# A gated linear recurrence and its feed-forward: the next head's first products among the last pieces of a head, scores and down stages in parts

## The edit

Mixer: the first nine products of the next head (query, forget gate, value) are put one by one between the pieces at the end of a head, and the copies out, activations and VectorE steps that go with them are moved along; the loop over heads is written out. EX gets a third buffer, which lies on KT, and the names LOGF, QDEC, KDEC, OB, OSQ, OSTD say which buffer holds what. A score takes only the later half of each block of queries (64 of 128 columns), goes to one bank, alternately 6 and 7, and is masked into SC in one operation. The bias of the gating is loaded to all 128 rows (bsB) and added by VectorE; its matmuls go. The scaling of the output is done in thirds, at the start of the next head. Feed-forward: the first tile of a down stage starts with the hidden tiles that are ready (`first_down_tile`), and an up stage waits third by third. Of most pieces only the new lines stand here.

```diff
+        EX.append(KT[:].rearrange("p n c -> p (n c)")[:, 0:T])
+        LOGF, QDEC, KDEC, OB, OSQ, OSTD = EX[0], EX[1], EX[2], V, EX[2], EX[1]
...
-            sp.dma_start(bsrow[:], a_b_s).then_inc(par_load, 16)
+            sp.dma_start(bsB[:], a_b_s.to_broadcast([P, HB, P])).then_inc(par_load, 16)
...
+            def raw_queries(h):
                 n = 18 * h
+                if h:
+                    act.wait_ge(x_ready, 9 * h - 1)
+                    act.wait_ge(lev_mm, 8 * h)
                 for c in range(3):
                     copy_out(c, n, Q)
                 act.wait_ge(d_ev, n + 6)
                 nc.scalar.activation(Q[:], Q[:], ACT.Silu).then_inc(q_act, 1)
+
+            def forgets(h):
...
+            def output_squares(h):
+
+                act.wait_ge(o_mm, h + 2)
+                for b, c in ((6, slice(0, 512)), (7, slice(512, SEQ)), (5, slice(SEQ, T))):
+                    nc.scalar.activation(OB[:, c], banks[b][:, 0:c.stop - c.start], ACT.Copy).then_inc(o_ev, 1)
+                act.wait_ge(o_ev, 3 * h + 3)
+                nc.scalar.activation(OSQ, OB[:], ACT.Square).then_inc(osq, 1)
...
+            def output_deviation(h):
                 for c in range(3):
-                    copy_out(c, n + 6, U)
-
+                    act.wait_ge(ms_mm, 3 * h + c + 1)
+                    nc.scalar.activation(OSTD[:, CH[c]], banks[3 + c][:, 0:CW], ACT.Sqrt, bias=epsrms[:],
+                                         scale=1.0 / P).then_inc(rms_std, 1)
...
+                    if i == 6:
+                        act.wait_ge(lev_mm, 8 * h + 5)
+                        nc.scalar.activation(QDEC[:], G[:], ACT.Exp).then_inc(exp_ready, 1)
+                    if i == 7:
+                        act.wait_ge(diff_ready, 8 * h + 8)
+                        nc.scalar.activation(KDEC, KDEC, ACT.Exp).then_inc(exp_ready, 1)
...
+                if h + 1 < HB:
+                    act.wait_ge(x_ready, 9 * h + 8)
+                    act.wait_ge(lev_mm, 8 * h + 8)
+                    copy_out(0, n + 18, Q)
...
+                if h + 1 < HB:
+                    forgets(h + 1)
+                output_squares(h)
+                if h + 1 < HB:
+                    values_out(h + 1, 0)
+                    state_stored(h)
+                    level_exp(h + 1, 0)
+                    output_deviation(h)
+                    values_out(h + 1, 1)
+                    values_out(h + 1, 2)
+                else:
+                    output_deviation(h)
+                    state_stored(h)
+
...
+                if i < 7:
+                    w = LEVELS[i]
+                    m = P // (2 * w)
+                    to = SC[:, 0:NP, :].rearrange("p n (m a w) -> p n m a w", a=2, w=w)[:, :, :, 1, :]
+                    late = mask.rearrange("p (m a w) -> p m a w", a=2, w=w)[:, :, 1, :]
+                    last = v.copy_predicated(to, late[:, None, :, :].to_broadcast([P, NP, m, w]),
+                                             banks[6 + i % 2][:].rearrange("p (n m w) -> p n m w", n=NP, w=w))
+                else:
+                    for b in range(2):
+                        last = v.copy_predicated(SC[:, 4 * b:4 * b + 4, :], mask[:, None, :].to_broadcast([P, 4, P]),
...
+            def decay_begun(h):
+
                 v.memset(SC[:], 0.0).then_inc(sc_zero, 1)
                 dve.wait_ge(f_ready, h + 1)
+                v.tensor_tensor_scan(G[:], resets[:], LOGF[:], 0.0, ALU.mult, ALU.add).then_inc(g_ready, 1)
+                dve.wait_ge(g_ready, h + 1)
+                diff(h, 0)
                 dve.wait_ge(q_act, h + 1)
                 dve.wait_ge(k_ready, h + 1)
+                decayed(h, 0)
+
+            def output_scaled(h):
+
+                for c in range(3):
+                    x = OB[:, CH[c]]
+                    dve.wait_ge(rms_std, 3 * h + c + 2)
+                    v.reciprocal(OSTD[:, CH[c]], OSTD[:, CH[c]]).then_inc(o_own, 1)
+                    dve.wait_ge(o_own, 6 * h + 2 * c + 1)
+                    v.scalar_tensor_tensor(out=x, in0=x, scalar=lbp[:, 12:13], in1=OSTD[:, CH[c]], op0=ALU.mult,
+                                           op1=ALU.mult).then_inc(o_own, 1)
+                    dve.wait_ge(o_own, 6 * h + 2 * c + 2)
+                    if c == 0:
+                        dve.wait_ge(sg_act, h + 1)
+                    v.tensor_tensor(R[:, h + HB, CH[c]], x, SGG[:, CH[c]], ALU.mult).then_inc(b_done, 1)
+
+            def mixer_head(h):
+                if h:
+                    output_scaled(h - 1)
+                turned(h, vi_tr, VB, vb_ready)
...
+                for b in range(2):
+                    r = R[:, h, 512 * b:512 * b + 512].rearrange("p (n t) -> p n t", n=4)
+                    v.tensor_tensor(r, banks[6 + b][:].rearrange("p (n t) -> p n t", n=4),
+                                    bsB[:, h:h + 1, :].to_broadcast([P, 4, P]), ALU.add).then_inc(a_psum, 1)
+                v.tensor_tensor(R[:, h, SEQ:T], banks[5][:, 256:256 + NS], bsS[:, h, :, :].rearrange("p n t -> p (n t)"),
+                                ALU.add).then_inc(a_psum, 1)
+                dve.wait_ge(a_psum, 3 * h + 3)
                 dve.wait_ge(u_act, h + 1)
+                v.tensor_tensor(R[:, h, :], R[:, h, :], U[:], ALU.mult).then_inc(a_done, 1)
+
+                if h + 1 < HB:
+                    keys_scaled(h + 1)
...
+                    if i < 7:
+                        late = right[:, c].rearrange("p (m a w) -> p m a w", a=2, w=LEVELS[i])[:, :, 1, :]
+                        last = t.matmul(banks[6 + i % 2][:, n * 64:n * 64 + 64], left[:, c], late, start=True, stop=True)
+                    else:
+                        last = t.matmul(banks[6 + n // 4][:, (n % 4) * P:(n % 4) * P + P], left[:, c], right[:, c], start=True, stop=True)
...
+            def unit(h, i):
+                j, c = divmod(i, 3)
+                if c == 0:
+                    pe.wait_ge(w_split, 12 * h + 2 * j + 5)
+                pe.wait_ge(d_ev, 18 * h + i + 1)
+                product(j % 2, KD, c, XH, XL)
...
+                following = (lambda i: unit(h + 1, i)) if h + 1 < HB else (lambda i: None)
+                pe.wait_ge(d_ev, 18 * h + 12)
+                if h:
+                    pe.wait_ge(rms_std, 3 * h + 1)
+                turn(U, 3, 5, P, vi_tr)
+                for i in range(9):
+                    unit(h, 9 + i)
+                    if i < 8:
+                        scores(h, i)
                 pe.wait_ge(x_ready, 9 * h + 9)
                 pe.wait_ge(vb_ready, 3 * h + 3)
+                pe.wait_ge(lev_read, 8 * h + 10)
+                turn(KDEC, 3, 5, P, kt_tr)
+                following(0)
                 pe.wait_ge(kt_ready, 3 * h + 3)
                 pe.wait_ge(v_act, h + 1)
                 turn(V, 6, 5, 0, v_tr)
                 for m in range(NP):
                     last = t.matmul(banks[3 + m // 4][:, (m % 4) * P:(m % 4) * P + P], KT[:, m, :], VB[:, m, :], start=True, stop=True)
                 last.then_inc(kv_mm, 1)
+                following(1)
+                following(2)
+                following(3)
                 pe.wait_ge(vt_ready, 2 * h + 2)
                 for m in range(NP):
+                    t.matmul(banks[6 + m // 4][:, (m % 4) * P:(m % 4) * P + P], VT[:, m, :], WT[:, h, :], start=True, stop=True)
+                t.matmul(banks[5][:, 256:256 + NS], VT[0:NS, NP, :], WS[:, h, :], start=True, stop=True).then_inc(sv_mm, 1)
+                following(4)
                 pe.wait_ge(vx_ready, h + 1)
                 pe.wait_ge(st_chain, 8 * h + 8)
@@ -1558,30 +1642,29 @@
                     last = t.matmul(banks[3 + b][:], KT[0:NS, NP, :], VX[:, 4 * b:4 * b + 4, :].rearrange("p n v -> p (n v)"),
                                     start=True, stop=True)
                 last.then_inc(skv_mm, 1)
+                following(5)
+                pe.wait_ge(a_psum, 3 * h + 3)
                 pe.wait_ge(s0_load, 16 * h + 16)
                 for m in range(NP):
                     to = banks[6 + m // 4][:, (m % 4) * P:(m % 4) * P + P]
                     t.matmul(to, VB[:, m, :], SC[:, m, :], start=True, stop=m == 0)
                     if m:
+                        t.matmul(to, SS[:, m - 1, :], QDEC[:, m * P:(m + 1) * P], start=False, stop=True)
                 t.matmul(banks[5][:, 0:NS], VB[0:NS, NP, :], SC[0:NS, NP, 0:NS], start=True, stop=False, skip_group_check=True)
                 for m in range(DEC):
+                    last = t.matmul(banks[5][:, DQ * m:DQ * m + DQ], S0[:, m, :], QDEC[:, SEQ + DQ * m:SEQ + DQ * m + DQ],
                                     start=False, stop=True, skip_group_check=True)
                 last.then_inc(o_mm, 1)
+                following(6)
+                output_mean_squares(h)
+                following(7)
+                following(8)
...
+            def first_down_tile(stage, kb, pairs):
+                pe.wait_ge(w_split, 2 * TB[stage] + 5)
+                pe.wait_ge(h_lo, 3 * pairs)
```

(21 more changed lines are left out.)

239 lines of the change are left out of this document (100 added, 139 removed).

## What the kernel has to compute

```python
def swiglu(h, wg, wu, wd):
    return (jax.nn.silu(h @ wg) * (h @ wu)) @ wd
...
    sv = jnp.einsum('hts,ncshd->ncthd', w.astype(vc.dtype), vc) + b_s.T[None, None, :, :, None]
    sv = sv.reshape(N, Lp, A_WIDTH)[:, :L]
    return u * sv, vh.reshape(N, L, A_WIDTH)
...
    def step(S, inp):
        qc, kc, vc, lf = inp
        G = jnp.cumsum(lf, axis=2)
        o_inter = jnp.einsum('nhtk,nhkv->nhtv', qc * jnp.exp(G), S)
        decay = jnp.exp(jnp.where(causal, G[:, :, :, None, :] - G[:, :, None, :, :], -jnp.inf))
        scores = jnp.einsum('nhtk,nhsk,nhtsk->nhts', qc, kc, decay)
        o_intra = jnp.einsum('nhts,nhsv->nhtv', scores, vc)
        G_last = G[:, :, -1:, :]
        S_new = jnp.exp(G_last[:, :, 0, :])[..., None] * S + jnp.einsum('nhsk,nhsv->nhkv', kc * jnp.exp(G_last - G), vc)
        return S_new, o_inter + o_intra
...
    u, v, bq, bf, bi, bg = jnp.split(h @ w_in, AB_SPLITS, axis=-1)
    a_out, a_v = chunk_gmlp(jax.nn.gelu(u), jax.nn.gelu(v), a_w_s, a_b_s, a_ln_g, a_ln_b)
...
    o = o * lax.rsqrt(jnp.mean(o * o, -1, keepdims=True) + RMS_EPS) * b_norm_g.astype(jnp.float32)
    o = (o.reshape(N, L, B_WIDTH) * jax.nn.silu(bg.astype(jnp.float32))).astype(h.dtype)
    y = jnp.concatenate([a_out, o], axis=-1) @ w_out
```

## Baseline

| | us |
|---|---|
| median of the runs | 3417.01 (3416.94 to 3417.04) |
| profiled execution | 3423.71 |
| its span | 3421.6 |
| TensorE busy | 3081.9 (90%) |
| VectorE, POOL, ScalarE busy | 1523.9, 929.8, 873.0 |
| mean granted clock of TensorE | 0.93 of full speed |

### One profiled run, no edit

One profiled execution on the slowest core, in us unless ns is written; L12 is line 12 of the kernel. 1 busy time (PEld: TensorE's weight loads), 2 busy tenths in 40 slices (PEclk: granted clock), 3 DMA queues, 4 the chain that ended last, 5 costly groups with the idle time before them and its releaser, 6 DMA issues.

```text
span 3421.6 us, 52739 instructions
## 1 busy us (share of the span) xinstructions
PE 3081.9 (90%) x20253; PEld 2836.6 (83%) x20253; DVE 1523.9 (45%) x1855; ACT 873.0 (26%) x1523; POOL 929.8 (27%) x461
## 2 busy tenths in 40 slices
PE   7888897789999999997988889888698999999997
PEld 6887886779999999996767777676497999999996
DVE  3554545662232221244665656656564333221236
ACT  3232321131101100105454554545403100110102
POOL 3211211224333333333111121111033333333331
PEclk9987987899999999998999999998799999999998
DMA  3110110101111111112334243332210111111111
GB/s 98 32 31 25 37 32 20 31 25 47 45 43 43 49 39 48 40 40 62 108 95 121 88 126 109 95 113 86 79 46 28 49 38 49 43 43 45 47 36 59
DMA packets 311748, 196.00 MB, mean 57 GB/s; under 512 B 12842, under 2 KB 309495, under 8 KB 311610
## 3 DMA queue, kind: packets, MB, share of 16 engines
q1 hardware_dynamic: 302522, 189.63, 18.6%
q10 hardware_dynamic: 9088, 4.52, 0.4%
HBM read 178.70 MB, written 15.40 MB: 57 GB/s over the span
## 4 chain that ended last, share of the span: by engine, by line
issue 52%; PE 20%; POOL 17%; DVE 6%; ACT 3%; DMA 1%; POOLq 1%; SPq 0%; DVEq 0%; ACTq 0%
POOL WH L564 9%; PE bank L1606 7%; POOL WL L567 6%; PE bank L1482 3%; PE bank L1741 2%; PE bank L1727 2%; DVE E L1243 2%; PE bank L1715 2%; PE bank L1652 1%; PE bank L1666 1%; DVE Z L1250 1%; DVE KTP L1268 1%; ACT E L797 1%; ACT E L799 1%; PE bank L1695 1%
## 5 line engine op out<-in xcount | busy, mean ns | idle before, releaser
L564 POOL TENSOR_TENSOR WH<-RAW,zero 128x1024 fp32r<-128x1024 f32 (+1 forms) x204 | 385.9, 1892 | 2350.3 <-PE bank L1482 1680.7
L1482 PE MATMUL bank<-XH,WH 128*128 128x352 f32 x2688 | 879.3, 327 | 42.3 <-POOL XL L613 22.9
L1482 PE MATMUL bank<-XH,WL 128*128 128x352 f32 x2688 | 868.7, 323 | 0.0
L1482 PE MATMUL bank<-XL,WH 128*128 128x352 f32 x2688 | 867.8, 323 | 0.0
L1482 PEld LDWEIGHTS bank<-XH,WH 128*128 128x128 f32 x2688 | 510.3, 190 | 50.2 <-issue 38.5
L1482 PE MATMUL bank<-HH,WH 128*128 128x352 f32 x1440 | 475.1, 330 | 60.2 <-DVE HL L1423 32.3
L567 POOL TENSOR_TENSOR WL<-RAW,WH 128x1024 fp32r<-128x1024 f32 (+1 forms) x204 | 514.1, 2520 | 16.0
L1482 PEld LDWEIGHTS bank<-XH,WL 128*128 128x128 f32 x2688 | 511.3, 190 | 0.0
L1482 PEld LDWEIGHTS bank<-XL,WH 128*128 128x128 f32 x2688 | 509.7, 190 | 0.0
L1482 PE MATMUL bank<-HH,WL 128*128 128x352 f32 x1440 | 468.2, 325 | 0.0
L1482 PE MATMUL bank<-HL,WH 128*128 128x352 f32 x1440 | 467.6, 325 | 0.0
(11 more groups left out here) (282 smaller groups left out, 3714.6 us busy)
## 6 DMA issues: line engine op xcount, KB each, us to landing
PG<-in_cache_k_dram SPq DMA_DIRECT2D x256, 128.0 KB, 2.3
PG<-in_cache_v_dram SPq DMA_DIRECT2D x256, 128.0 KB, 2.3
RAW<-in_ffn_w_gate_dram SPq DMA_DIRECT2D x44, 512.0 KB, 3.8
RAW<-in_ffn_w_up_dram SPq DMA_DIRECT2D x44, 512.0 KB, 3.8
RAW<-in_ffn_w_down_dram SPq DMA_DIRECT2D x32, 512.0 KB, 3.9
RAW<-in_c_w_in_dram SPq DMA_DIRECT2D x28, 512.0 KB, 4.6
RAW<-in_ab_w_in_dram SPq DMA_DIRECT2D x24, 512.0 KB, 3.7
...
```

Source lines behind the costliest of these rows:

```text
L564: nc.gpsimd.tensor_tensor(WH[slot][:, 0:kb, :], RAW[slot][:, 0:kb, :], zero[:].to_broadcast([P, kb, P]), ALU.add).then_inc(w_split, 1)
L1482: last = t.matmul(bank[:, 0:CW], w[slot][:, k, :], x[:, k, CH[c]], start=n == 0, stop=n == 3 * kb - 1)
```

## On the chip

Faster: a run takes 4.7% less time than it did.

The changed kernel takes **3256.8 us** (median of four runs, 3251.9 to 3262.0) against 3417.0: a ratio of 0.9526, 95% interval 0.9514 to 0.9538. The forecast was 3252, with a range of 3222 to 3290. The profiled execution took 3258.3 us, its span 3256.3; from span to span the gain is 165.3 us, which is the 165 of the sum, and from median to median 160.2. That the first hits the sum so closely is in part luck: the profiled execution of before lay 6.7 us above its median, that of the changed kernel 1.5.

The account below looks back on a forecast made before the run. TensorE's in-order queue was taken as the bound, its loss being waits and half clock. Mixer 117 us plus feed-forward 48 made 165, taken from the 3417.0 median: 3252 us, range 3222 to 3290.

Parts of the forecast that it names:

- head 0: Mixer, first head, one value transposition to the next: 138.97 us falls to 105.4, a gain of 33.6.
- hand-over: Heads 1 to 3: TensorE waits 2.7 us for VectorE at level 1's score, plus 1.7 of clock: 4.4 each.
- last stretch: Last head, value transposition to the output projection's first product: 104.6 us against 128.7, gain 24.
- mixer up to the projection: Layer 0's mixer: 94 us from heads 0 to 2 plus 24 from the last, less 1 at the start: 117.
- behind it: Feed-forward: down-stage waits of 32.3 us, 12 of half clock and 4 of up-stage waits go: 48 us.
- Key transposition: Before each head's key transposition: scaled keys' exponential moves ahead of the last product's copy, so waits totalling 31.2 us go.
- Gating and clock: End of a head: gating takes 2.3 us without bias matmuls; today's clock fall was put to its single-row matmuls.
- Level block: Each head's products and scores: eight levels at 5.91 us, nothing booked for narrower scores; block 52.3 us.
- The rival of shorter scores: Level block: narrower scores take less time, seven a head at 1.02 us less, 28 us, 3224; chance 9%.
- The rival that the hand-over is the bound: Between heads: splits and late squares cost 10 us more a head, 30 for three heads, 3282; chance 22%.
- Value step: Values' bias step: a split for slot 0 can meet it, costing 0 to 2 us; 1 taken.
- Start: Kernel start: the larger bias transfer makes TensorE's first instruction, and everything with it, 0.9 us later (0 to 2).

Follow-up runs that it names:

- e1: Kernel before with only the feed-forward part added (new down and up stage starts, old mixer): 3367.0 us, ratio 0.986, 48.7 us less than before.
- e11: Changed kernel with the exponential of the scaled keys on ScalarE behind the last product's copy again, as before: 3283.4 us, ratio 0.9603.
- e7: Changed kernel with the gating's bias by one-row matmuls again, VectorE copying the sums out instead of adding: 3294.9 us, ratio 0.9643.
- e3: Changed kernel with each narrow score matmul of 64 columns issued as two of 32 with the same weights: 3303.2 us, ratio 0.9657.

## Looking back

### Why the prediction was right, and where it wasn't

The place of the loss, the three places of gain and their sizes were right; the sum is close also because errors of both signs stand in it.

| term | forecast | measured |
|---|---|---|
| head 0 | 105.4 | 104.6 |
| hand-over in heads 1, 2, 3, wait and clock | 4.4 each | 3.6 + 1.7, 3.6 + 3.4, 3.7 + 3.4 |
| last stretch | 104.6 | 106.2 |
| mixer up to the projection | 117 | 627.79 - 513.24 = 114.5 |
| behind it | 48 | 165.3 - 114.5 = 50.8; alone 48.7 (e1) |

*Key transposition: right.* No wait is left, and e11 shows that ScalarE's order of the keys' exponential was the larger part of it, 4.58 of the 7.8 us a head, 26.6 us in four heads with the clock.

*Gating and clock: right in kind.* The fall at 307.5 of the earlier trace rows was put to the single-row matmuls; e7 brings such falls back, though the single row itself isn't shown to be the cause. With 38 us the bias edit is the largest single part of the mixer's gain that a run has isolated, and the prediction gave it no line of its own beyond the instructions that go.

*Level block: nearly right in sum, by two terms that it did not hold.* A level takes 5.63 us and not 5.91. The narrower score has only 0.06 of this, close to the 0 that was booked; the rest is a wait for VectorE's masked copy, which stood in the 5.91 and which the sum took over unseen. Against that stands the wait of 0.97 that I hadn't foreseen: the sample score has one bank for two levels, and behind the keys' difference the half-width masked copies of the last two levels take 1.33 to 1.36 us where those of the coarser levels take 0.7. The rival of shorter scores was sized wrongly as a whole: e3 shows the price to lie with the instruction. Trainium skill, "TensorE: Matmul & The Clock Gate", section "LDWEIGHTS (loading the stationary operand)", counts the stationary columns; e3 agrees, with 1.93 times the duration for twice the loads, though no run here varies the stationary columns.

*Hand-over: the mechanism right, the size low.* TensorE came 26.2 us behind the end of the output matmuls (278.63 to 304.79; forecast 24.8, and a fall of the clock at 278.5 on top), VectorE's operand at 29.7 and not at 27.5. VectorE in head 2 of the changed kernel:

```profile
288.97 2.35 DVE L1161 RECIPROCAL EX<-EX 128x352 f32<-128x352 f32 x1 [0.48 <-ACT EX L697]
...
294.80 1.15 DVE L1163 SCALAR_TENSOR_TENSOR V<-V,lbp,EX 128x352 f32<-128x352 f32 x1
295.98 2.61 DVE L1168 TENSOR_TENSOR R<-V,SGG 128x352 f32<-128x352 f32 x1
...
301.51 0.52 DVE L1168 TENSOR_TENSOR R<-V,SGG 128x352 f32<-128x352 f32 x1
```

and the step on ScalarE that the forecast's chain didn't hold, with the split on POOL:

```profile
304.70 1.28 ACT L656 ACT_TABLE_LOAD   x1 [10.61 <-DVE EX L1101]
```

```profile
295.65 2.56 POOL L565 TENSOR_TENSOR WL<-RAW,WH 128x1024 fp32r<-128x1024 f32 x1
```

The split did stall the scaling, as forecast (2.61 for 0.52 and 1.15 for 0.58): 13.1 us from 288.97 to 302.0, where I had 12. Behind the roots ScalarE has to load the exponential's table again, 1.28 us, which I had counted ahead of the root and not behind it. The clock behind the wait cost 1.7 us in one head and 3.4 in two; I had 1.7 for all. The rival that the hand-over is the bound named the right place with too many mishaps.

*Value step: wrong, at no cost.* The bias step did meet a split in heads 0 and 1 (3.11 us for 1.42), but the product ahead hid it. That head 0 still comes within 0.8 us of its forecast is luck: the shorter levels, some 2 us, stand against the wait of 0.97 and the 1.7 us of the fall at 169.5, and none of the three was in the sum.

*Start: wrong.* TensorE's first instruction came 1.29 us later, close to the estimate of 0.9, but not everything with it. The 1.29 is one pair of traces: the wait for this transfer is 16.4 us in before and 17.0 in e1, which has the small one too, and 16.8 to 17.7 in the eleven traces with the large one, so its price isn't shown. The changed kernel, then before:

```profile
17.68 0.34 PE L1529 MATMUL bank<-ident,EX 64*128 64x64 f32 x1 [17.68 <-DMA bsB<-in_a_b_s_dram]
...
42.87 0.63 PE L1559 MATMUL bank<-XH,WH 128*128 128x352 f32 x1 [4.19 <-issue]
```

```profile
42.73 0.63 PE L1482 MATMUL bank<-XH,WH 128*128 128x352 f32 x1 [3.45 <-issue]
```

The first product is 0.14 us later, since TensorE waits for other engines between the two anyway; the first value transposition is 0.45 earlier. The step that failed is "and everything with it".

*What the sum hid.* The hand-over's wait was placed rightly, yet I never asked what the overlap as such is worth. The state update's 2.7 us and the hand-over's 4.4 stood in one list, the gelu only in the last head; all three put beside each other would have shown a gain near zero, and the loosened hand-over as the next edit. What the other parts of the mixer's 113 us are (three EX, half copies, thirds at the end) was not run apart. By kind the traces tell it: over the four stretches of the mixer, which got 114 us shorter, TensorE idles some 52 us less, half clock costs some 40 less, and some 22 are work that went, the one-row matmuls above all.
